# Norm of the memory tokens beside the mixer's output projection, norm of the queries beside the memory keys

**Trace summary.** How to read it: one execution, slowest core, us unless ns; L and a number is a source line. 1 busy time by engine, 2 the same in 40 slices (tenths; PEclk the granted TensorE clock), 3 DMA queues, 4 the chain that set the end, 5 groups by cost and what they waited for, 6 DMA issues and landing times.

```text
span 3673.3 us, 32325 instructions
## 1 busy us (share of the span) xinstructions
PE 2882.7 (78%) x8696; PEld 1449.3 (39%) x8696; DVE 2548.4 (69%) x5651; ACT 1509.2 (41%) x3964; POOL 1525.6 (42%) x1176
## 2 busy tenths in 40 slices
PE   6998999797998788788878888767666666666666
PEld 5777544676733333343323333222222222222222
DVE  3453454443477877888778777877787787778776
ACT  3221596422233543554344433443344334434343
POOL 0000111000055555545555555555656655566654
PEclk9999999898999899989999999888899888889988
DMA  2101002212399999999999999999999999999998
GB/s 81 41 24 46 1 1 103 86 63 80 123 415 418 420 415 416 408 406 419 418 413 417 409 415 413 406 409 416 418 405 420 414 414 414 417 413 416 416 413 347
DMA packets 177619, 1156.07 MB, mean 315 GB/s; under 512 B 19984, under 2 KB 22048, under 8 KB 46240
## 3 DMA queue, kind: packets, MB, share of 16 engines
q0 software_dynamic: 147456, 1073.81, 71.1%
q1 hardware_dynamic: 29984, 80.26, 6.1%
HBM read 1149.80 MB, written 4.19 MB: 314 GB/s over the span
## 4 chain that ended last, share of the span: by engine, by line
DMA 39%; PE 11%; ACT 8%; issue 7%; DVE 5%; POOL 2%; POOLq 0%; DVEq 0%; ACTq 0%
DMA early_rows<-in_uv,choice_index 21%; DMA rows<-in_uv,choice_index 18%; PE expert_acc L2201 10%; ACT L2077 2%; ACT L1367 2%; DVE expert_own_acc L1951 2%; DVE early_rows L1975 1%; ACT expert_wt L2079 1%; POOL early_rows L1467 1%; ACT expert_dg L2088 1%; DVE rows L1975 1%; ACT expert_wt L2077 1%; POOL rows L1467 1%; ACT choice_best L1367 1%; PE expert_side L2127 0%
## 5 line engine op out<-in xcount | busy, mean ns | idle before, releaser
L2201 PE MATMUL expert_acc<-early_rows,expert_dg 128*128 128x512 f32 x1756 | 954.8, 679 | 370.6 <-ACT expert_dg L2088 367.5
L1467 POOL DMA_INDIRECT early_rows<-in_uv,choice_index x586 | 843.1, 1439 | 724.2 <-PE expert_acc L2201 393.6
L2201 PE MATMUL expert_acc<-rows,expert_dg 128*128 128x512 f32 x1316 | 733.5, 693 | 299.3 <-ACT expert_dg L2088 297.4
L1975 DVE CUSTOM_DVE_ANT_0 early_rows<-early_rows,expert_xn 128x1024 f32<-128x1024 f32 x586 | 716.8, 1223 | 319.4 <-DMA early_rows<-in_uv,choice_index 315.3
L1467 POOL DMA_INDIRECT rows<-in_uv,choice_index x438 | 632.6, 1444 | 551.2 <-PE expert_acc L2201 313.0
L2077 ACT ACTIVATE expert_wt<-expert_dot 128x1 f32<-128x1 f32 x1024 | 208.9, 204 | 1475.6 <-DVE expert_dot L1975 1474.7
L2201 PEld LDWEIGHTS expert_acc<-early_rows,expert_dg 128*128 128x128 f32 x1756 | 344.9, 211 | 937.9 <-ACT expert_dg L2088 625.9
L1975 DVE CUSTOM_DVE_ANT_0 rows<-rows,expert_xn 128x1024 f32<-128x1024 f32 x438 | 535.7, 1223 | 233.8 <-DMA rows<-in_uv,choice_index 229.0
L2201 PEld LDWEIGHTS expert_acc<-rows,expert_dg 128*128 128x128 f32 x1316 | 265.3, 216 | 736.9 <-ACT expert_dg L2088 489.8
L2088 ACT ACTIVATE expert_dg<-ident,expert_wt 128x128 f32<-128x128 f32 x768 | 309.6, 403 | 24.9
L2079 ACT ACTIVATE expert_wt<-expert_wt,choice_gate 128x1 f32<-128x1 f32 x1024 | 303.9, 297 | 33.4
(11 more groups left out here) (356 smaller groups left out, 3945.1 us busy)
## 6 DMA issues: line engine op xcount, KB each, us to landing
early_rows<-in_uv,choice_index POOLq DMA_INDIRECT x586
H<-in_x SPq DMA_DIRECT2D x8, 1024.0 KB, 10.2
pq_w_raw<-in_w_pq SPq DMA_DIRECT2D x16, 512.0 KB, 3.3
expert_w_raw<-in_w_pq SPq DMA_DIRECT2D x32, 256.0 KB
rows<-in_uv,choice_index POOLq DMA_INDIRECT x438
stick_w_raw<-in_w_feat SPq DMA_DIRECT2D x8, 512.0 KB, 3.3
tok_w_raw<-in_w_tok SPq DMA_DIRECT2D x8, 512.0 KB, 4.3
out_w_raw<-in_w_out SPq DMA_DIRECT2D x8, 512.0 KB, 6.7
```

Of the source, the lines that this page charges most:

```text
L1467: pool.indirect_dma_start(out=self.rows[R % self.ROWS], out_offset=None, in_=uv, in_offset=bass.IndirectOffsetOnAxis(ap=index, axis=0), bo ...
L1975: nc.vector.tensor_tensor_reduce(rows[R % ROWS][:, 0:D], rows[R % ROWS][:, 0:D], xn[:, :], 1.0, 0.0, ALU.mult, ALU.add, dot[:, h % 2, r:r ...
L2201: last_mm = nc.tensor.matmul(acc[:, h * HALF:(h + 1) * HALF], dg[:, n % DG, :], rows[R % ROWS][:, D + h * HALF:D + (h + 1) * HALF], start= ...
```

**Old kernel.**

- median of 3 runs (3675.47 to 3676.82): 3676.73 us
- the profiled execution's own time: 3675.01 us
- its span in the profile: 3673.3 us
- TensorE matmul busy: 2882.7 us (78%)
- VectorE busy: 2548.4 us (69%)
- ScalarE busy: 1509.2 us (41%)
- GpSimd busy: 1525.6 us (42%)
- mean granted TensorE clock: 0.921 of full speed

**Reference program.**

```python
def _rmsnorm(x, g):
    xf = x.astype(jnp.float32)
    y = xf * lax.rsqrt(jnp.mean(xf * xf, axis=-1, keepdims=True) + EPS)
    return (y * g.astype(jnp.float32)).astype(x.dtype)
...
        h = h + mix @ w_out[i]
        h = h + _mem_xattn(_rmsnorm(h, g_mem_q[i]), _rmsnorm(mem, g_mem_kv[i]),
                           w_mq[i], w_mkv[i], w_mo[i])
        h = h + _peer(_rmsnorm(h, g_ffn[i]), w_pq[i], sub_keys[i], peer_u[i], peer_v[i])
    return _rmsnorm(h, g_final)
```

**Patch.** The norm stage between the two products goes. The output projection gets a stage function of its own, written out without a loop, in which ScalarE, TensorE and VectorE also do the norm of the two memory blocks between the weight pieces; the squares of the memory tokens are taken after piece 1 and not at the end, and `w_out` has two raw slots in place of four. The memory keys get one too, in which the four blocks of queries are normed between the eight tiles. The first piece of the key weights is fetched during the output projection. (Comments and a repeated GpSimd block are cut.)

```diff
--- before.py
+++ after.py
@@ -495,6 +495,243 @@
                     for b in range(nb):
                         dve.wait_ge(piece_done, U * nb * c + (nb * (U + 1) + b + 1))
                         evac(c, b, banks[b]).then_inc(bank_free, 1)
+    co.end_phase()
+class BlocksNorm:
+    def __init__(self, co, name, cx, tok, nb, gain, place, sums, rstd, S):
+        self.co, self.tok, self.nb, self.gain, self.place, self.S = co, tok, nb, gain, place, S
+        self.sums, self.rstd = sums, rstd
+        (self.var_ready, self.logged, self.guess_ready, self.stepped, self.rstd_ready, self.scaled, self.turned, self.gained,
+         self.hi_ready, self.lo_ready) = (co.sem(f"{name}_{n}") for n in (
+             "var_ready", "logged", "guess_ready", "stepped", "rstd_ready", "scaled", "turned", "gained", "hi_ready", "lo_ready"))
+        self.var, self.tmp = (co.sb(f"{name}_{n}", [P, nb], ctx=cx) for n in ("var", "tmp"))
+        self.xs = co.sb(f"{name}_xs", [P, S, D], ctx=cx)
+        self.full = co.sb(f"{name}_full", [P, S, KT, P], ctx=cx)
+        self.pt = [cx.enter_context(co.nc.psum_tensor(f"{name}_pt{j}", [P, KT, P], F32)) for j in range(S)]
+    def variance(self, dve):
+        self.co.nc.vector.tensor_scalar(self.var[:, :], self.sums, 1.0 / D, EPS, ALU.mult, ALU.add).then_inc(self.var_ready, 1)
+    def guess(self, act):
+        act.wait_ge(self.var_ready, 1)
+        Chain(act, self.logged)(self.co.nc.scalar.activation(self.tmp[:, :], self.var[:, :], ACT.Ln))
+        self.co.nc.scalar.activation(self.rstd, self.tmp[:, :], ACT.Exp, scale=-0.5).then_inc(self.guess_ready, 1)
+    def refine(self, dve):
+        dve.wait_ge(self.guess_ready, 1)
+        rstd_steps(Chain(dve, self.stepped), self.co.nc, self.sums, self.var[:, :], self.tmp[:, :], self.rstd)
+        dve.sem_inc(self.rstd_ready, 1)
+    def scale(self, act, b):
+        act.wait_ge(self.rstd_ready, 1)
+        if b >= self.S:
+            act.wait_ge(self.turned, b - self.S + 1)
+        self.co.nc.scalar.activation(self.xs[:, b % self.S, :], self.tok(b), ACT.Copy,
+                                     scale=self.rstd[:, b:b + 1]).then_inc(self.scaled, 1)
+    def turn(self, pe, b):
+        pe.wait_ge(self.scaled, b + 1)
+        if b >= self.S:
+            pe.wait_ge(self.gained, b - self.S + 1)
+        for k in range(KT):
+            last = self.co.nc.tensor.transpose(self.pt[b % self.S][:, k, :], self.xs[:, b % self.S, k * P:(k + 1) * P],
+                                               self.co.ident[:, :])
+        last.then_inc(self.turned, 1)
+    def take(self, dve, b):
+        if b >= self.S:
+            dve.wait_ge(self.lo_ready, b - self.S + 1)
+        dve.wait_ge(self.turned, b + 1)
+        self.co.nc.vector.tensor_tensor(self.full[:, b % self.S, :, :], self.pt[b % self.S][:, :, :],
+                                        self.gain.unsqueeze(2).broadcast_to([P, KT, P]), ALU.mult).then_inc(self.gained, 1)
+    def high(self, act, b):
+        act.wait_ge(self.gained, b + 1)
+        high(self.co.nc, self.place(b)[0], self.full[:, b % self.S, :, :]).then_inc(self.hi_ready, 1)
+    def low(self, dve, b):
+        dve.wait_ge(self.hi_ready, b + 1)
+        low(self.co.nc, self.place(b)[1], self.full[:, b % self.S, :, :], self.place(b)[0]).then_inc(self.lo_ready, 1)
+def mixer_out_phase(co, x, nb, w, add, loads, tok, m_tok, sums, gain, m_place, rstd):
+    nc = co.nc
+    w.begin()
+    piece_done, bank_free = w.used, co.sem("mixout_bank_free")
+    extra, squared, memory_summed = (co.sem(f"mixout_{n}") for n in ("extra", "squared", "memory_summed"))
+    U = w.U
+    KP = KT * P // HALF
+    with ExitStack() as cx:
+        banks = [cx.enter_context(nc.psum_tensor(f"mixout_bank{j}", [P, HALF], F32)) for j in range(nb)]
+        junk = cx.enter_context(nc.psum_tensor("mixout_junk", [P, D], F32))
+        norm = BlocksNorm(co, "memnorm", cx, lambda b: m_tok[:, b, :], MB, gain, m_place, sums[:, 0:MB], rstd, 1)
+        block = cx.enter_context(nc.Block())
...
+        @block.sync
+        def _(sp):
+            def more():
+                for dst, src in loads:
+                    sp.dma_start(dst, src).then_inc(extra, 16)
+            w.loads(sp, more)
+            co.fetch_upcoming(sp)
+        @block.tensor
+        def _(pe):
+            pe.sem_inc(piece_done, 2 * nb)
+            for n in range(w.n):
+                c, j = divmod(n, U)
+                if n == 4:
+                    norm.turn(pe, 0)
+                pe.wait_ge(w.ready, n + 1)
+                for b in range(nb):
+                    if j == 0:
+                        pe.wait_ge(bank_free, nb * c + b + 1)
+                    if n == 5 and b == 2:
+                        norm.turn(pe, 1)
+                    for q in range(KP):
+                        k = KP * j + q
+                        last = product(nc, banks[b][:, :], x(k, b), w.operand(j, slice(q * HALF, (q + 1) * HALF)),
+                                       k == 0, k == KT - 1)
+                    last.then_inc(piece_done, 1)
+        @block.scalar
+        def _(act):
+            act.preload_act_table_set(LN_EXP)
+            link = Chain(act, squared)
+            for n in range(w.pre, w.n):
+                w.highs(act, n, n % U)
+                if n == 1:
+                    act.wait_ge(extra, 16 * len(loads))
+                    for b in range(MB):
+                        link(nc.scalar.activation(junk[:, :], m_tok[:, b, :], ACT.Square, accum_out=sums[:, b:b + 1]))
+                    act.sem_inc(memory_summed, 1)
+                if n == 3:
+                    norm.guess(act)
+                if n == 4:
+                    norm.scale(act, 0)
+                if n == 5:
+                    norm.high(act, 0)
+                    norm.scale(act, 1)
+                if n == 6:
+                    norm.high(act, 1)
+            co.high_of_next(act)
+            for b in range(nb):
+                act.wait_ge(bank_free, nb * (w.n // U) + b + 1)
+                link(nc.scalar.activation(junk[:, :], tok(b), ACT.Square, accum_out=sums[:, MB + b:MB + b + 1]))
+        @block.vector
+        def _(dve):
+            dve.sem_inc(bank_free, nb)
+            for n in range(w.pre, w.n + 1):
+                c = n // U - 1
+                if n < w.n:
+                    w.lows(dve, n, n % U)
+                else:
+                    co.low_of_next(dve)
+                if n and n % U == 0:
+                    dve.wait_ge(extra, 16 * len(loads))
+                    for b in range(nb):
+                        dve.wait_ge(piece_done, U * nb * c + (nb * (U + 1) + b + 1))
+                        add(c, b, banks[b]).then_inc(bank_free, 1)
+                if n == 2:
+                    dve.wait_ge(memory_summed, 1)
+                    norm.variance(dve)
+                if n == 3:
+                    norm.refine(dve)
+                if n == 4:
+                    norm.take(dve, 0)
+                if n == 5:
+                    norm.low(dve, 0)
+                    norm.take(dve, 1)
+                if n == 6:
+                    norm.low(dve, 1)
+    co.end_phase()
+def memory_keys_phase(co, x, w, out, tok, sums, gain, place, rstd):
+    nc = co.nc
+    w.begin()
+    bank_full, bank_free = w.used, co.sem("memk_bank_free")
+    U, nb, FIRST = w.U, NB // 2, 3
+    with ExitStack() as cx:
+        banks = [cx.enter_context(nc.psum_tensor(f"memk_bank{j}", [P, HALF], F32)) for j in range(U)]
+        norm = BlocksNorm(co, "qnorm", cx, tok, nb, gain, place, sums, rstd, 2)
+        block = cx.enter_context(nc.Block())
...
+        @block.sync
+        def _(sp):
+            w.loads(sp)
+            co.fetch_upcoming(sp)
+        @block.tensor
+        def _(pe):
+            pe.sem_inc(bank_full, 2)
+            for n in range(w.n):
+                if 0 <= n - FIRST < nb:
+                    norm.turn(pe, n - FIRST)
+                pe.wait_ge(w.ready, n + 1)
+                if n >= U:
+                    pe.wait_ge(bank_free, n - U + 1)
+                for k in range(KT):
+                    last = product(nc, banks[n % U][:, 0:MEM], w.operand(n, slice(k * P, (k + 1) * P)), x(k, 0),
+                                   k == 0, k == KT - 1)
+                last.then_inc(bank_full, 1)
+        @block.scalar
+        def _(act):
+            act.preload_act_table_set(LN_EXP)
+            norm.guess(act)
+            for n in range(w.pre, w.n):
+                w.highs(act, n, n % U)
+                b = n - FIRST
+                if -1 <= b < nb - 1:
+                    norm.scale(act, b + 1)
+                if 0 <= b < nb:
+                    norm.high(act, b)
+            co.high_of_next(act)
+        @block.vector
+        def _(dve):
+            norm.variance(dve)
+            norm.refine(dve)
+            for n in range(w.pre, w.n + 1):
+                if n < w.n:
+                    w.lows(dve, n, n % U)
+                else:
+                    co.low_of_next(dve)
```

(39 more changed lines are left out.)

**Predicted.** Projection and keys were taken as bound by TensorE, in stages that follow one another, so savings reach the end. Freed 26 us minus 8.5 (projection) minus 12 (keys) gave 5.5 us gained: 3671 us, range 3664 to 3677.

**Effect.** Run time stayed within half a per cent, down by 0.24%.

The changed kernel takes 3666.42 us in the median of 19 runs (3663.48 to 3672.68), the kernel before 3676.64 us in 19 runs beside it (3673.53 to 3678.30). The ratio is 0.9976 with a 95% interval of 0.9969 to 0.9983: 10.2 us or 0.28% less in the medians, 0.24% by the ratio, between 6.3 and 11.4 us by the interval. The profiled execution after the change took 3668.79 us, 6.2 us less than the one before (3675.01); the spans are 3667.1 and 3673.3 us.

What follows compares the result with a forecast made beforehand.

Steps and rivals of the forecast that it cites:

- the sum: Whole change: 26 us freed, minus 8.5 in the projection and 12 in the memory keys, 5.5 us gained.
- The likeliest class: Whole kernel: time within 0.2% of the kernel before, chance 0.60; faster by over 0.2% had 0.34.
- The gap: Norm stage between output projection and memory keys: taking it out frees about 26 us between the two products.
- The projection: Output projection: grows by 8 to 9 us, 5 us of idle TensorE and 3.5 us of block turns.
- two of its terms: Output projection: 5 us of TensorE idle before piece 2, plus 3.5 us for two block turns at 1.7 us.
- The named cause: Output projection: piece 2 loads behind 5 MB of tokens and its split waits for the memory tokens; 5 us lost.
- The transpositions of the two memory blocks: Output projection: two turns of a block at 10.42/6 = 1.7 us add 3.5 us.
- the case named for a slower outcome: Projection loses its clock, key tiles take one more hand-over: 15 us more, 3686 us; slower by over 0.2%, chance 0.06.
- The keys: Memory keys: grow by 12 us, from the variance wait, a loop in four tiles and a late last tile.
- a wait of the second weight piece for the queries' variance: Memory keys, start: piece 1 waits for the variance and its refinement, about 2 us.
- The loop: Memory keys, four of eight tiles: take, high, next weight high and low, copy; about 5.2 us against 3.2 per tile.
- a late last tile: Memory keys, end: with the last tile late, the loop's cost comes to about 10 us, 12 in all.

**Why the prediction came out as it did.**

**Main cause.** The change takes out a norm stage that stood alone between two products, and with it the stage's start and end, in which TensorE waited 7.3 and 5.5 us. The time from the last product of the output projection to the first of the memory keys fell from 28.0 to 2.9 us, by 25.1 us; the projection grew by 8.4 us and the keys by 9.9 us, because the norm's work now runs inside them. That leaves 6.8 us in the first trace and 7.6 us in a second trace of the same kernel; the runs gave 10.2 us (interval 6.3 to 11.4) and, in a second set, 7.6 us.

**The time.** The forecast was 3671 us with a range of 3664 to 3677, and 3666.42 us was measured. The direction and the range held; of the 10.2 us gained the sum had 5.5. The likeliest class, no more than 0.2% from the time before (a chance of 0.60), did not come: it is 0.24% faster by the ratio, with an interval from 0.17% to 0.31% that reaches over that bound.

**The gap.** Forecast: about 26 us freed; the trace has 25.1. With only the two memory blocks moved out of the stage 4.9 us were freed, with only the four blocks of queries moved 11.5 us, and the other 8.7 us go only when no block is left. TensorE's waits at the two ends of the stage do not shrink with its work: 12.8 us together with six blocks in it, 13.3 with four, 12.3 with two. The 16.4 us that went with the blocks are less than the 18.3 us that the same blocks cost inside the two products. So what the whole change gains is the stage's start and end (in the place of which a wait of 2.6 us stays at the start of the keys), and a half alone was 2.6 us slower or 1.8 us faster than before, neither clear of the scatter.

**The projection, 8 to 9 us forecast, 8.4 measured.** That the sum agrees is luck, as two of its terms were wrong and cancelled. The named cause was right: piece 2 of the weights and the memory tokens lay behind other loads, piece 2 behind 5 MB. The tokens landed at 634.2 us (forecast 633.6), the wait was 4.5 us (forecast 5). Piece 2 landed at 635.5 us, 14.6 us after its issue, where the quickest piece took 3.2 us; so the memory tokens and their squares made up at most 1.2 us of the wait. With the memory tokens loaded first and the residual tokens behind piece 3, the projection fell from 54.3 to 47.2 us and the kernel was 8.4 us faster than the changed one. The Trainium skill, "DMA: Bandwidth & Descriptors", section "Queues, rings and completion order", says that a DMA engine takes the descriptors of one ring in order. The 14.6 us of piece 2 agree with that.

The transpositions of the two memory blocks, sized at 1.7 us a block from the old stage, took 1.03 us of TensorE a block and cost 1.9 us together, not 3.5. And the loss of clock after the wait was not in the sum, only in the case named for a slower outcome: after 4.5 us without a product TensorE ran the first products at a granted clock of 1.00, and then from 640.3 to 643.2 us at 0.50. The 24 products of piece 2 took 7.2 us and not the 5.4 us of before, 1.7 us more. Without the wait, in the run with the residual tokens later, this stretch ran at 1.00. The Trainium skill, "TensorE: Matmul & The Clock Gate", section "HAM oscillation — how this bites in real kernels", tells of products that restart at half clock after waiting for data. The trace agrees but for the first products, which still ran at full clock.

**The keys, 12 us forecast, 9.9 and 8.8 us measured.** The forecast was a wait of the second weight piece for the queries' variance (2 us), four tiles in which a loop closes at 5.2 us against 3.2 (8 us), and a late last tile (2 us). The loop was the right one: VectorE multiplies a block by the gain, ScalarE makes its high part and then that of the next weight piece, VectorE makes that piece's low part and copies a tile out. It closed in 4.8 us, against 2.9 us for a tile before, so its four tiles cost 7.6 us, near the forecast. The transpositions of the first block, ahead of the loop, were in no term and cost 0.8 us. The terms that missed are the other two. In place of the wait of 2 us the first two tiles took 1.4 us longer than before in the first trace, all of it low clock and no wait, and 0.4 us in the second, which waited 1.5 us but ran its first tile at full clock. And the last tile took 2.9 us, like a tile before. That is 2 to 3 us less than forecast for the keys; against it stand 0.9 us less from the gap, and so the traces show 6.8 and 7.6 us where the sum had 5.5.

**The rest stays open.** The two traced executions of the main comparison took 3675.01 and 3668.79 us, 6.2 us apart, and the 6.8 us of the two products and the gap account for that. The medians are 10.2 us apart, because the traced execution after the change was 2.4 us above its median and the one before 1.6 us below its own. Where the other executions differ was not traced for these runs, but the traces show two places with scatter of that size. The projection's first product started anywhere from 617.3 to 620.9 us in the traces of kernels that do the same work up to there, and the stretch from the last product of the keys to the first of the experts took 290.7 to 294.0 us. Which of them makes the 3 to 4 us is not known.

**What to carry to other kernels.**

A short stage between two products can cost a start and an end that do not shrink with its work, here 12 to 13 us of waiting: moving a part of it into its neighbours may then gain nothing, where moving all of it does. When work is moved beside a product, ask which load it brings forward on a shared queue and who waits behind that load; here the order of the loads was worth as much as the whole change. And size a moved operation at the clock of the place where it goes, not of the place it leaves: a block's transposition was sized at 1.7 us and took 1.03.

**What the hardware showed that was not expected.**

The same transposition of 128 by 128 float32 took 421 ns in the median (272 to 477) in the old norm stage, where the mean granted clock was 0.61, and 272 ns between the products of the projection at a clock of 1.00. In the old stage:

```profile
L285 PE MATMUL memnorms_pt<-ident,memnorms_xs x48: 272/421/477, 674.4 to 688.8; 128*128 128x128 f32 x48
```

The Trainium skill, "TensorE: Matmul & The Clock Gate", section "Part 4: PE-mode transpose", says that transpositions do not count as busy for the clock as products do. The trace agrees in that the slow ones stand in a stage that had no products; among products they had the full clock.

The clock at a stage's start differs between two executions of one kernel: in the first trace of the changed kernel the first 5.9 us of the memory keys ran at 0.50 with 27 matmuls, in the second the first 5.8 us at 1.00 with 34, after a gap of about 3 us in both.

```profile
678.10:684.00 5.90, 5.86 (x27) 0.50 0.37 103
```

```profile
677.20:683.00 5.80, 4.34 (x34) 1.00 0.34 103
```

The keys took 34.3 and 33.2 us; in the second trace TensorE waited 1.5 us for the second weight piece in that stretch.
